# A two-layer decoder step: norms, head outputs and query parts placed anew at the joints between stages, and feature products cut in two halves of 288 columns

### What does this kernel compute?

```python
for i in range(DEPTH):                                   # DEPTH = 2
    a = rmsnorm(h, norm_mix[i])
    z = a @ w_in[i]                                      # split into the inputs of four head groups
    mix = concat[hgrn2(z_A), gated_delta_net(z_B), conformer_conv(z_C), multi_scale_pool(z_D)]
    h = h + mix @ w_out[i]
    h = h + peer(rmsnorm(h, norm_ffn[i]))                # queries, top-16 of 128 x 128 keys, gelu(x @ u) , gate @ v
    gate = sigmoid(rmsnorm(h, norm_ple[i]) @ ple_gate_w[i])
    h = h + gate * (p[i] @ ple_proj_w[i])
y = rmsnorm(h, norm_final)
```

### What does the change do?

- The norm's steps become functions of one tile (`turn`, `scale`, `turned`), called between the tiles of the stage ahead. The transposes of the last tile come after the first products of the next stage.
- A feature-major product is cut at column 288 (`HALF`) in place of 512: 288 and 288 columns in place of 512 and 64.
- `head_out` of tile i-1 in the gated delta net's chain is put off by one step; the last two come after the chain. The product with `w_out` waits for the head outputs tile by tile.
- The low parts of the queries' weights and inputs are made by VectorE in place of GpSimd; their weights are loaded during the product with `w_out`, whose weights have moved in memory.
- The last norm, and the first norm of layer 1, go between the tiles of PLE. Layer 1's first weights are loaded during PLE. One tile (`GATHER`) has its norm and transposes for PLE after row 48 of 128 of the expert product.
- ScalarE's roots and sigmoids now take turns in PLE.

The core of the diff:

```diff
+TURN_ROW = 48
@@ memory
-    place["at"] = TMP
+    place["at"] = TMP + TMPW - KT * D
     WO = region(KT, D)
@@ TensorE
+        def feature_half(L, j, part):
+            pe.wait_ge(sem(f"wf{j % NWF}_loaded"), at("wf", L, j))
+            w = WF[:, j % NWF, :]
+            c0, c1 = (0, HALF) if part == "p" else (HALF, TOK)
+            for i in range(3) if part == "p" else range(NT):
+                pe.wait_ge(dve_done, at("drained", "xt", 3 * L, i, 1))
...
+                ins = mm(b[:, 0:c1 - c0], w[:, k * 128:(k + 1) * 128], XT[:, k, c0:c1], ...)
         for L in range(DEPTH):
-            norm_turn(3 * L)
-            all_xt(3 * L)
-            for j in range(FM_FIRST):
-                feature_major(WF[:, j % NWF, :], ("z", L, j), ("fm", L, j))
+            if L == 0:
+                for i in range(NT - 1):
+                    turn(0, i)
+            feature_half(L, 0, "p")
+            feature_half(L, 1, "p")
+            turn(3 * L, NT - 1)
+            feature_half(L, 0, "s")
+            feature_half(L, 1, "s")
+            for j in range(2, FM_FIRST):
+                feature_tile(L, j)
...
-            for kind in ("ha", "ga"):
-                for i in range(NT):
-                    pe.wait_ge(dve_done, at(kind, L, i))
+            for i in range(NT):
+                pe.wait_ge(dve_done, at("ha", L, i))
...
             for i in range(NT):
                 R = ROWS[i]
+                pe.wait_ge(dve_done, at("ga", L, i))
                 for half in range(2):
...
+                if i:
+                    turn(3 * L + 1, i - 1)
-            norm_turn(3 * L + 1)
-            pe.wait_ge(pool_done, at("xr", L))
...
+            query_half(0, "p")
+            turn(3 * L + 1, NT - 1)
+            query_half(1, "p")
+            query_half(0, "s")
+            query_half(1, "s")
+            for j in range(2, KT):
+                query_half(j, "p")
+                query_half(j, "s")
...
+                if j == TURN_ROW:
+                    turn(3 * L + 2, GATHER)
...
-            norm_turn(3 * L + 2)
-            all_xt(3 * L + 2)
+            ple_half(0, 0)
+            turn(3 * L + 2, 1)
+            ple_half(0, 1)
+            turn(3 * L + 2, 2)
+            ple_half(1, 0)
+            turn(3 * L + 2, 3)
+            ple_half(1, 1)
+            turn(3 * L + 2, SAMPLE)
+            ple_half(2, 0)
+            ple_half(2, 1)
+            if L + 1 < DEPTH:
+                turn(3 * L + 3, 0)
+            ple_half(3, 0)
...
+            ple_half(SAMPLE, 1)
+            if L + 1 < DEPTH:
+                turn(3 * L + 3, 3)
@@ VectorE
-                if i:
-                    head_out(L, i - 1, "g", ...)
-            head_out(L, SAMPLE - 1, "g", ...)
+                if i >= 2:
+                    head_out(L, i - 2, "g", ...)
+            for i in range(SAMPLE - 2, SAMPLE):
+                head_out(L, i, "g", ...)
+            def wq_low(j):
+                dve.wait_ge(act_done, at("wq_high", L, j))
+                dve.did(TT(UR[:, j % 2, 1, :], WQ[:, j % NWF, :], UR[:, j % 2, 0, :].bitcast(F32), ALU.subtract)...)
+            def xr_low(i):
+                cols = slice(COL[i], COL[i] + ROWS[i])
+                dve.wait_ge(act_done, at("xr_high", L, i))
+                dve.did(TT(XR[:, 1, :, cols], XT[:, :, cols], XR[:, 0, :, cols].bitcast(F32), ALU.subtract)...)
+            wq_low(0)
...
             for i in range(NT):
                 for half in range(2):
                     add_h(L, i, half, "wo", 3 * L + 1)
-            norm(3 * L + 1)
+                if i:
+                    turned(3 * L + 1, i - 1)
+                    if i >= 2:
+                        xr_low(i - 2)
+                scale(3 * L + 1, i)
+            xr_low(NT - 2)
+            wq_low(1)
+            turned(3 * L + 1, NT - 1)
+            xr_low(NT - 1)
+            for j in range(2, KT):
+                wq_low(j)
@@ ScalarE
+            act.wait_ge(pe_done, at("filled", "vo", L, SAMPLE, 1))
+            rms(3 * L + 2, 1)
+            rms(3 * L + 2, 2)
+            sigmoid(0, 0)
+            rms(3 * L + 2, 3)
+            sigmoid(0, 1)
...
@@ GpSimd
-            for i in range(NT):
-                pool.did(eng.tensor_tensor(XR[:, 1, :, cols], XT[:, :, cols], XR[:, 0, :, cols].bitcast(F32), ALU.subtract)...)
-            for j in range(KT):
-                pool.did(eng.tensor_tensor(UR[:, j % 2, 1, :], WQ[:, j % NWF, :], UR[:, j % 2, 0, :].bitcast(F32), ALU.subtract)...)
```

More of the change, by code:

```diff
@@ L589, in bank_s, with padded_parts @@
     def bank_s(b):
-        return b[:, 0:SAM].rearrange("p (b w) -> p b w", b=NB)
+        return b[:, SEQ - HALF:HALF].rearrange("p (b w) -> p b w", b=NB)
+    def padded_parts(part, t, c, width, halo_w, step, b):
+        first, last = (0, HALF) if part == "p" else (HALF, SEQ)
+        here = (t[:, c, halo_w + first:halo_w + last], b[:, 0:last - first], slice(first, last), part == "p")
+        if part == "p":
+            return [here]
+        return [here, (halo_s(t, c, width, halo_w, step), bank_s(b), slice(SEQ, TOK), True)]
     def bc(ap, axis, n):
@@ L774, in feature_major @@
-        def feature_major(w, label, mark):
-            for part, c0, c1 in (("p", 0, SEQ), ("s", SEQ, TOK)):
-                pe.wait_ge(*bank_free())
[L778 to L783, removed]
@@ L785, in all_xt, with turn @@
-        def all_xt(u):
-            for i in range(NT):
-                pe.wait_ge(dve_done, at("drained", "xt", u, i, 1))
+        def turn(u, i):
+            R = ROWS[i]
+            pe.wait_ge(dve_done, at("xn", u, i))
+            if u == 0 and i == 0:
+                pe.wait_ge(sem("const_loaded"), at("consts"))
+            for half in range(2):
+                pe.wait_ge(*bank_free())
+                b = fill("xt", u, i, half).rearrange("p (k r) -> p k r", k=4)
+                for k in range(4):
+                    ins = eng.transpose(b[:, k, 0:R], XN[0:R, i % 2, (4 * half + k) * 128:(4 * half + k + 1) * 128],
+                                        ident[0:R, 0:R])
+                pe.did(ins.then_inc(pe_done, 1), "filled", "xt", u, i, half)
@@ new lines, in feature_half @@
+        def feature_half(L, j, part):
[4 more added lines that the diff above has]
+                pe.wait_ge(dve_done, at("drained", "xt", 3 * L, i, 1))
+            pe.wait_ge(*bank_free())
+            b = fill("z", L, j, part)
+            for k in range(KT):
+                ins = mm(b[:, 0:c1 - c0], w[:, k * 128:(k + 1) * 128], XT[:, k, c0:c1],
+                         start=(k == 0), stop=(k == KT - 1))
+            pe.did(ins.then_inc(pe_done, 1), "filled", "z", L, j, part)
+            if part == "s":
+                counts.same(("fm", L, j), ("filled", "z", L, j, "s"))
@@ L1216, in _, with query_half @@
                     pe.did(ins.then_inc(pe_done, 1), "filled", "wo", L, i, half)
-            norm_turn(3 * L + 1)
-            pe.wait_ge(pool_done, at("xr", L))
+                if i:
+                    turn(3 * L + 1, i - 1)
             PARTS = ((0, 0), (1, 0), (0, 1))
-            for j in range(KT):
[L1229 to L1238, removed]
+            def query_half(j, part):
+                c0, c1 = (0, HALF) if part == "p" else (HALF, TOK)
+                pe.wait_ge(dve_done, at("wq_low", L, j))
+                pe.wait_ge(dve_done, at("xr_low", L, 2 if part == "p" else NT - 1))
+                pe.wait_ge(*bank_free())
+                b = fill("qt", L, j, part)
+                for k in range(KT):
+                    for n, (wp, xp) in enumerate(PARTS):
+                        ins = mm(b[:, 0:HALF], UR[:, j % 2, wp, k * 128:(k + 1) * 128], XR[:, xp, k, c0:c1],
+                                 start=(k == 0 and n == 0), stop=(k == KT - 1 and n == 2))
+                pe.did(ins.then_inc(pe_done, 1), "filled", "qt", L, j, part)
+                if part == "s":
+                    counts.same(("wq", L, j), ("filled", "qt", L, j, "s"))
+            query_half(0, "p")
[6 more added lines that the diff above has]
+                query_half(j, "s")
             pe.wait_ge(sem("keys_loaded"), at("keys", L))
@@ L1370, in _, with ple_half @@
             pe.wait_ge(sem("pt_loaded"), at("pt", L))
-            for i in range(NT):
+            def ple_half(i, half):
                 R = ROWS[i]
                 cols = slice(COL[i], COL[i] + R)
[L1374 to L1385, removed]
+                hs = slice(half * 512, (half + 1) * 512)
+                pe.wait_ge(dve_done, at("drained", "xt", 3 * L + 2, i, 1))
+                pe.wait_ge(*bank_free())
+                b = fill("pg", L, i, half)
+                for k in range(KT):
+                    ins = mm(b[0:R, :], XT[:, k, cols], WG[:, k, hs], start=(k == 0), stop=(k == KT - 1))
+                pe.did(ins.then_inc(pe_done, 1), "filled", "pg", L, i, half)
+                pe.wait_ge(*bank_free())
+                b = fill("pp", L, i, half)
+                for k in range(2):
```

(108 more changed lines are left out.)

262 lines of the change are left out of this document (132 added, 130 removed).

### Where does the old version spend its time?

One profiled execution on the slowest core, in us unless ns is written; L12 is line 12 of the kernel. 1 busy time (PEld: TensorE's weight loads), 2 busy tenths in 40 slices (PEclk: granted clock), 3 DMA queues, 4 the chain that ended last, 5 costly groups with the idle time before them and its releaser, 6 DMA issues.

```text
span 4350.9 us, 56606 instructions
## 1 busy us (share of the span) xinstructions
PE 4144.6 (95%) x22010; PEld 3451.7 (79%) x22010; DVE 2799.2 (64%) x4743; ACT 1507.5 (35%) x2285; POOL 1908.9 (44%) x1222
## 2 busy tenths in 40 slices
PE   8989879999999999999899898899999999999998
PEld 4568479999999988888355694899999999878873
DVE  5654238964888777776266542389548887777762
ACT  1342035543333333333113411355433333333331
POOL 0013048897777664111001220588867775631100
PEclk9988889999999999999999789999999999999999
DMA  3110126665888899996021100366668888999950
GB/s 111 43 13 6 45 98 223 213 220 197 308 308 308 313 328 334 323 329 232 14 73 36 11 32 33 113 217 222 211 216 296 304 314 322 312 337 330 327 201 22
DMA packets 389289, 858.81 MB, mean 197 GB/s; under 512 B 88352, under 2 KB 236064, under 8 KB 385312
## 3 DMA queue, kind: packets, MB, share of 16 engines
q1 hardware_dynamic: 266144, 578.11, 39.3%
q0 software_dynamic: 67584, 201.57, 13.4%
q10 hardware_dynamic: 55296, 75.52, 4.7%
HBM read 723.51 MB, written 131.54 MB: 197 GB/s over the span
## 4 chain that ended last, share of the span: by engine, by line
PE 74%; DVE 14%; POOL 6%; ACT 2%; issue 2%; DMA 2%; SPq 0%; ACTq 0%; DVEq 0%; POOLq 0%
PE banks L1351 21%; PE banks L1284 20%; PE banks L780 8%; PE banks L1331 4%; PE banks L1379 3%; PE banks L1214 3%; PE banks L1235 2%; PE banks L1296 2%; POOL u_stage L1929 2%; DVE peer_scores L2431 2%; PE banks L858 1%; POOL u_stage L1922 1%; PE banks L1057 1%; DVE peer_scores L2453 1%; DVE peer_scores L2428 1%
## 5 line engine op out<-in xcount | busy, mean ns | idle before, releaser
L1351 PE MATMUL banks<-v_parts,gated_parts 128*128 128x512 f32 x4608 | 1046.1, 389 | 7.5 <-DVE gated_parts L2592 5.8
L1351 PEld LDWEIGHTS banks<-v_parts,gated_parts 128*128 128x128 f32 x4608 | 864.4, 188 | 189.1 <-issue 9.8
L1914 POOL DMA_INDIRECT peer_gates<-peer_v,u_stage x384 | 550.6, 1434 | 813.6 <-DVE normed L2588 562.9
L1284 PE MATMUL banks<-peer_x_parts,u_parts 128*128 128x448 f32 x3168 | 663.4, 367 | 0.0
L1284 PEld LDWEIGHTS banks<-peer_x_parts,u_parts 128*128 128x128 f32 x3168 | 589.5, 188 | 44.3
L1787 ACT ACTIVATE v_parts<-v_stage 128x1024 fp32r<-128x1024 f32 x256 | 271.3, 1060 | 583.6 <-PE banks L1351 581.7
L2571 DVE TENSOR_TENSOR v_parts<-v_stage,v_parts 128x1024 fp32r<-128x1024 f32 x256 | 313.6, 1225 | 247.3 <-ACT v_parts L1787 247.3
L1284 PE MATMUL banks<-peer_x_parts,low_s 128*128 128x448 f32 x1696 | 398.2, 367 | 0.0
L1922 POOL DMA_INDIRECT u_stage<-gelus,u_stage x256 | 348.4, 1361 | 77.7 <-issue 77.6
L1713 ACT ACTIVATE u_stage<-banks 128x448 f32<-128x448 f32 x256 | 139.2, 544 | 662.3 <-PE banks L1284 639.4
L2548 DVE SCALAR_TENSOR_TENSOR normed<-peer_gates,u_stage,normed 128x1024 f32<-128x1024 f32 x254 | 326.6, 1286 | 60.6 <-DMA peer_gates<-peer_v,u_stage 48.1
(11 more groups left out here) (349 smaller groups left out, 6861.4 us busy)
## 6 DMA issues: line engine op xcount, KB each, us to landing
v_stage<-peer_v SPq DMA_DIRECT2D x256, 512.0 KB, 5.1
u_stage<-peer_ut SPq DMA_DIRECT2D x244, 512.0 KB, 5.3
dense_gelus<-u_stage ACTq DMA_DIRECT2D x256, 224.0 KB
gates<-peer_gates SPq DMA_DIRECT2D x16, 3072.0 KB, 12.0
u_stage<-gates SPq DMA_DIRECT2D x64, 768.0 KB, 6.8
gated<-dense_gelus SPq DMA_DIRECT2D x256, 192.0 KB, 4.7
x<-peer_ut SPq DMA_DIRECT2D x64, 512.0 KB, 4.9
u_raw<-peer_ut SPq DMA_DIRECT2D x64, 512.0 KB, 5.2
```

The costliest lines, as they stand in the source:

```text
L1284: ins = mm(PS[:, d % 2, 0:DW], u_part(n, a, k), XR[:, b, k, DENSE0:TOK], start=(k == 0 and m == 0), stop=(k == KT - 1 and m == 2))
L1351: ins = mm(vo[2 * t + half], HR[:, s, a, t * 128:(t + 1) * 128], VR[:, s, b, half * 512:(half + 1) * 512], start=(j == 0 and m == 0), stop ...
L1914: eng.indirect_dma_start(out=GU[:, t % 4, :], out_offset=None, in_=din["peer_v"].rearrange("l i j d -> (l i j) d"), in_offset=bass.Indirec ...
```

### How long did it take before?

| what | us |
|---|---|
| median of 3 runs | 4360.12 (4358.3 to 4362.72) |
| the profiled launch's own time | 4353.06 |
| its span | 4350.9 |
| TensorE busy | 4144.6 (95%) |
| VectorE busy | 2799.2 (64%) |
| GpSimd busy | 1908.9 (44%) |
| ScalarE busy | 1507.5 (35%) |
| mean granted TensorE clock | 0.966 |
| longest total waits of TensorE: L770 (transposes of a norm) for VectorE | 43.6 in 21 waits |
| L1235 (queries) for GpSimd | 23.7 in 2 waits |
| L936 for ScalarE | 18.3 in 2 waits |
| L1296 for GpSimd | 16.1 in 4 waits |
| L858 for ScalarE | 15.1 in 2 waits |
| L1182, L1214 for VectorE | 12.6 and 11.6 |

### Did it help?

Run time went down by 3.6%.

The changed kernel takes 4200.74 us (median of 8 runs, 4196.45 to 4203.97) against 4358.45 us (8 runs, 4354.55 to 4366.26) in the same comparison: ratio 0.9636, 95% interval 0.9625 to 0.9646. It is 157.7 us faster.

What follows compares the result with a forecast made beforehand. The prediction took TensorE, busy for 95% of the span, as the bound. Features 39 us, joints and start together 61, and the gated delta net 24 sum to 124, giving 4236; with 7 taken off, 4243 us, range 4213 to 4285.

Steps and rivals of the forecast that it cites:

- The feature products: Feature-major products: cut at 288 columns, a weight tile takes 7.73 us, 1.1 saved on 40 tiles, less some waits: 39 us.
- The joints around PLE: Norms around PLE: 6.5 us saved twice before PLE, 11 from PLE to layer 1, 9 at the end.
- The gated delta net's chain: Head outputs put off: three steps lose 2 to 3 us each, `w_out` starts 6 sooner; about 12 a layer, 24.
- The joint between w_out and the queries: Between `w_out` and the queries 22.2 us pass; 13 saved, twice, after transposes and a wait that stay.
- about 5: Joint between `w_out` and the queries: the transposes stay, at about 5 of its 22.2 us.
- about 4: Joint between `w_out` and the queries: about 4 us of waiting for the last prompt tile's low part stay.
- I take off 7 for waits that the finer interleaving brings: Whole kernel: finer interleaving brings new waits, so 7 us come off the summed saving, 4236 becoming 4243.
- The rival of the forecast: PLE and `w_out` product: in-order transposes stall TensorE at every tile, 288-column halves pace no better; about 4385 us; slower 0.02.

### Why was the prediction too careful?

Forecast were 4243 us with a range of 4213 to 4285; measured were 4200.7 against 4358.5 before, 157.7 us less and not the 117 forecast. The savings came at all the places that the forecast named, each within 5 us of its price but for the joint ahead of the queries. Its main fault is a term put at nothing: the start of the expert products, 17.8 us in the traces.

The main cause of the outcome is that TensorE, busy for 95% of the span, lost work (the feature products) and waits (at the joints between stages), and that nearly all of it was on the chain that sets the time. Each part put back alone in the changed kernel gives: feature products cut at 512 columns again 4237.3 us (36.6 more), the norm before the queries whole again 4226.6 (25.8), the norms around PLE whole again 4226.9 (26.2), head outputs of the gated delta net early again 4212.8 (12.1), the high parts of the first expert weights late again 4212.3 (11.5), GpSimd for the queries' low parts again 4201.8 (no difference). The largest single part is the cut of the feature products; the norms among the tiles are larger together, 52 us. The six sum to 113 of the 158. The other 44 come back in no run.

What was right:

- The feature products. The forecast read from the trace that a record of 64 columns takes 123 ns where its columns need 54, and priced the cut at 39 us. Measured by putting it back: 36.6. A tile went from 8.84 to 7.79 us in a layer's first ten and from 8.79 to 7.96 in most others; the forecast had 7.73. In the trace before, a record of 128 columns (L1331, 1536 of them in 187.8 us) takes 122 ns, as long as one of 64, and every record has a weight load of its own: through the sixteen 64-column records the loads run without a gap, while ahead of each load among the 512-column records the load path sits idle for 0.24 us. So what holds the short records looks to be the loads; no run changed the loads alone. The Trainium skill, "TensorE: Matmul & The Clock Gate", section "LDWEIGHTS (loading the stationary operand)", gives a weight load of P columns P / 1.2 ns; for the 128 columns here that makes an estimate of 107. The trace's 123 ns a record is near it and above it.
- The joints around PLE. Priced at 6.5 twice, 11 and 9, together 33; the traces show 7.5, 7.8, 9.3 and 8.1, together 32.8. With the norms put back whole, 26.2 come back.
- The gated delta net's chain. It was priced at 24: a wait of 2 to 3 us for a root in each of three steps, and w_out 6 us sooner. With early head outputs put back, VectorE waits 1.29, 2.17 and 2.68 us for the root in the last steps, and w_out starts 5.8 us behind the chain's last product where it started 11.6 behind it before. The two traces show 19.4 for both layers; against the mean of six traces in which this stage is the same it is 25 (see the granted clock below).

What failed, by size:

- A term was missing: the start of the expert products. The forecast put nothing down for the stretch from the queries to the experts. But the diff also let ScalarE make the high parts of the first four blocks of expert weights during the last query tiles, and in the kernel before TensorE waited 6.4 us for the low part that hangs on them, and then ran the first product at a granted clock of 0.53, 5.17 us in layer 0 where it takes 3.01 now (4.49 in layer 1). The traces have 17.8 us less in that stretch, both layers together; the part put back alone costs 11.5, and brings back the wait of 6.4 and a first product of 5.49. The wait stood in the list of waits before, as 16.1 us of L1296 for GpSimd.
- The joint between w_out and the queries was forecast at 13 us saved a layer; it was 16.3 and 18.7, 9 more in all. Two prices in that step were too high. The transposes, said to keep "about 5" us, cost 3.7 ahead of the first query product: 2.7 for three tiles among the products of w_out, whose stage grew from 70.5 to 73.2 us, and 1.0 for the fourth. The wait for the last prompt tile's low part, said to be "about 4", was 2.1. The 5 us came from the joint itself, where the transposes kept TensorE busy for 6.2 us at a granted clock of 0.67; with the whole norm put back, eight of them take 1.97 us behind the gaps, and 1.09 in a busy stretch. The step also left open why the joint was long. Had it been GpSimd's low parts, GpSimd put back would have cost about 12 us a layer; 1.1 came back, which is within the spread, while the whole norm put back cost 25.8 with VectorE's low parts.
- "I take off 7 for waits that the finer interleaving brings" had the wrong sign. Such waits are not in the trace: apart from the one at the start of the launch, the transposes wait 1.9 us in the whole launch, against 27.9 before. VectorE and ScalarE need 28.8 and 34.0 us in the 91.6 us of PLE, and TensorE waits for nothing there in either layer. The rival of the forecast, a stall at every tile, is out by the same number.
- The granted clock was left out of the sum. Its mean over a launch was between 0.963 and 0.967 before, and between 0.974 and 0.978 after. Where TensorE is the bound that is time: the first sixteen records of PLE, behind the idle joint, took 8.80 us before and take 7.06 now. What the clock gives in all can't be read from these runs, since it also varies from launch to launch. The gated delta net's stage shows that. These are windows over it, of layers 0 and 1, before:

```profile
285.89:474.74 188.85, 163.92 (x1334) 147.94 (x1335) 95.66 (x164) 51.99 (x113) 43.68 (x49) 0.81 0.08 29
2442.71:2637.49 194.78, 172.19 (x1335) 155.42 (x1335) 95.64 (x164) 51.99 (x113) 43.68 (x49) 0.76 0.07 28
```

of the changed kernel in its profiled launch:

```profile
265.88:446.50 180.62, 167.58 (x1335) 151.95 (x1336) 90.34 (x156) 51.26 (x111) 43.70 (x49) 0.79 0.08 31
2353.58:2537.15 183.57, 169.67 (x1335) 153.62 (x1336) 90.36 (x156) 51.26 (x111) 43.69 (x49) 0.78 0.08 30
```

and of the kernel that differs from it only behind this stage (GpSimd's low parts):

```profile
266.94:442.59 175.65, 161.02 (x1335) 145.92 (x1336) 90.09 (x156) 51.72 (x112) 43.65 (x49) 0.83 0.09 33
2349.30:2528.89 179.59, 164.97 (x1335) 149.65 (x1336) 90.00 (x156) 51.25 (x111) 43.67 (x49) 0.81 0.08 31
```

  The columns are length, busy time of TensorE, its weight loads, VectorE, ScalarE and GpSimd, clock, DMA share and GB/s. The same instructions of this stage take 180.6 and 183.6 us in one launch, and 175.7 and 179.6 in the other, with clocks of 0.79 and 0.78 against 0.83 and 0.81. That is 9 us between two launches, and these two are the ends of a range: six traces in which the stage is the same have 355.2 to 364.2 us for both layers, 358.5 on average. The stage took 383.6 in the one trace before, so it saves 19 to 28 us and 25 on average, close to the 24 forecast. The changed kernel's profiled launch is the slowest of the six in this stage, 5.7 us above their mean. That accounts for most of the 7.1 us by which its time lies above its median, and so for part of the 12.5 by which the traces understate the timed difference. The Trainium skill, "TensorE: Matmul & The Clock Gate", section "What's actually happening", says that the throttled state is the default and activity releases it. The windows agree in two places, with 0.50 in the 5 us behind the wait of 6.4 and 1.00 inside busy stages. They do not at the start of the launch, where the profile shows 1.00 although TensorE was idle for 15.8 us.

Added up, the traces show 27.9 us more saved than forecast: 17.8 at the start of the experts, 9 at the joint before the queries, 7 for the deduction that was not needed and 2 each in the query stage and ahead of PLE, less 4.5 for the features and 4.6 for the delta net; the rest is under 2. Another 12.5 are in the timed runs and not in the two traces, and 1.7 come from the kernel before, whose median the forecast took at 4360.1.

What stays open: 44 us come back in no run. 12.5 of them are the part of the timed difference that the two traces don't show. The traces place 2.9 at the start of the launch and 2.3 in the query stage. The others are what the stages saved in the traces beyond what their parts cost when undone: about 8 at the joint before the queries (35.0 against 25.8 and 1.1), 7 in the delta net's stage (19.4 against 12.1, of which the earlier start of w_out is about 6 in layer 0), 6 at the start of the experts (17.8 against 11.5) and 7 around PLE (32.8 against 26.2). How much of this is the clock, how much is kept parts such as the earlier loads of weights, and how much is that two undone parts together would cost more than their sum, was not measured.

### What carries over to other kernels?

At a joint, put the next norm's steps behind each tile of the stage ahead and leave the last tile's for after the first product of the next stage; here, which engine did the small steps mattered less (1.1 us) than that they were spread (25.8). When you price a joint, take the length of small matmuls from a busy stretch and not from the gap itself, and count what the product right behind the gap loses at the lower clock. And price every line of a diff that a wait in the profile points at, also where its description does not name it.

### What was unexpected of the hardware?

- A wait of 6.4 us cost more than itself: the 24 records behind it took 5.49 us at a granted clock of 0.50 (1.2 GHz), and 3.01 at 1.00 (2.4 GHz) in the kernel without the wait.
- Where TensorE's work is many short matmuls with gaps, one stage with the same instructions differed by 5.0 us (180.6 and 175.7) between two launches, with the granted clock at 0.79 and 0.83. In such a stage one trace is no measure of a difference of a few microseconds.
- A float32 record of 288 columns takes 243 ns, 0.84 ns a column, as one of 512 does (429 ns); one of 128 takes 122 ns and one of 64 takes 123.
- Roots and sigmoids in turn need 31 loads of ScalarE's tables in a launch where they needed 7 (1.28 us each). TensorE waited for none of them in the PLE stages.
